# mLSTM layer: scores from the product of the query and key weights, gate weights multiplied through, scores in three passes

## The edit

The host now lays out the transposed query and key weights of a head in two blocks, each with two of the four slices of the inner dimension of both. TensorE multiplies query weights by key weights (`product_of`), a 512 x 512 product for each head, and multiplies the gate weights through both. ScalarE and VectorE split the product into high and low parts. The product is then applied to the latent tokens of x alone (the context has no queries any more), and the result, split again, is multiplied with x itself, as stationary operand, for the scores: three fp32r passes instead of one float32 matmul. The gate sums read x (both parts) and xm. The scale of the keys is applied when the scores are read out. The convolved x has four buffers instead of three, and VectorE's smaller jobs are placed between taps of the convolution.

```diff
+        wq, wk = (blocks(np.asarray(x[n][0, h]).T, 512, 4) for n in ("m_w_q_2", "m_w_k_2"))
+        halves = [np.concatenate([w[:, :, D * j:D * j + D] for w in (wq, wk)], 2) for j in range(2)]
+        seq += [("raw", f"gate{h}", g), ("split", f"qk{h}", np.concatenate(halves))]
         if h < 3:
             seq.append(("split", f"xm{h + 1}", blocks(w_in[:, after])))
-        seq += [("split", f"q{h}", blocks(x["m_w_q_2"][0, h], 512, 4)),
-                ("split", f"k{h}", blocks(x["m_w_k_2"][0, h], 512, 4)),
-                ("raw", f"gate{h}", g)]
...
         for h in range(HM):
+            order += [("qk", h, n) for n in range(4)]
             order += [("xm", h + 1, n) for n in range(8) if h + 1 < HM]
-            order += [(what, h, n) for what, many in (("v", 6), ("q", 8), ("k", 8), ("s", 6)) for n in range(many)]
+            order += [(what, h, n) for what, many in (("v", 6), ("q", 4), ("s", 6)) for n in range(many)]
...
+                def product_of(h):
+
+                    q0, open_bank = firsts[f"qk{h}"][1], []
+                    pe.wait_ge(w_cond, firsts[f"gate{h}"][1] + 1)
+                    if h:
+                        pe.wait_ge(*gates_read_by(h))
+                    for half in range(2):
+                        s = (q0 + half) % SPL
+                        wh, wl = (w[:, s].rearrange("p (k c) -> p k c", k=4) for w in (whi, wlo))
+                        pe.wait_ge(w_split, q0 + half + 1)
+                        for n, w in enumerate((wh, wl)):
+                            for g in range(4):
+                                k = 4 * (g // 2) + 2 * half + g % 2
+                                o = pe.matmul(ps[GW * g:GW * g + GW, 5], gate_w[h % 2][:, GW * k:GW * k + GW], w[:, g].bitcast(F32),
+                                              start=half == 0 and n == 0, stop=half == 1 and n == 1)
+                                if n == 0 and g == 0:
+                                    o.then_inc(w_used, 1)
+                        if half:
+                            o.then_inc(*fold_ready.inc())
+                        for m in range(4):
+                            if half == 0:
+                                open_bank.append(tile_bank())
+                            for k in range(2):
+                                for j, (a, b) in enumerate(((wh, wh), (wh, wl), (wl, wh))):
+                                    o = pe.matmul(ps[:, open_bank[m]], a[:, k, P * m:P * m + P], b[:, 2 + k],
+                                                  start=half == 0 and k == 0 and j == 0, stop=half == 1 and k == 1 and j == 2)
+                            if half:
+                                o.then_inc(*PE.up(acc_ready))
+                    pe.wait_ge(*fold_out.at(h + 1))
+                    for m in range(4):
+                        o = pe.matmul(ps[:, 4, GW * m:GW * m + GW], fold_in[:, P * m:P * m + P], C("fold"), start=True, stop=True)
+                    o.then_inc(*folded.inc())
                 xm_of(0)
                 for h in range(HM):
                     xm = xms[h % 2]
+                    product_of(h)
                     if h + 1 < HM:
                         xm_of(h + 1)
...
                     pe.wait_ge(*PE.need(sem("xc_ready"), 4))
-                    for n in "qk":
-                        block_of(pe, firsts[f"{n}{h}"][1], 0, xch, xcl, 4, 512, tokens=spans, bank_free=bank_free)
-                    pe.wait_ge(*taken("k", h, 7))
...
+                    pe.wait_ge(*taken("qk", h, 3))
+                    for m in range(4):
+                        b = tile_bank()
+                        for k in range(4):
+                            for j, (w, x) in enumerate(((qk_h, xch), (qk_h, xcl), (qk_l, xch))):
+                                o = pe.matmul(ps[:, b], w[:, m, k], x[:, k, LAT], start=k == 0 and j == 0, stop=k == 3 and j == 2)
+                        o.then_inc(*PE.up(acc_ready))
+                    pe.wait_ge(*folded_out.at(h + 1))
                     for b, (t0, nt_) in zip((4, 5), spans):
-                        for j, src in enumerate((qx, kx2, xm)):
+                        for j, src in enumerate((xm, xch, xcl)):
...
+                    pe.wait_ge(*taken("q", h, 3))
                     for s in range(6):
                         b = tile_bank()
                         for m in range(4):
-                            o = pe.matmul(ps[:, b], kx2[:, m, P * s:P * s + P], qx[:, m, LAT], start=m == 0,
-                                          stop=m == 3)
+                            for j, (x, q) in enumerate(((xch, qh), (xch, ql), (xcl, qh))):
+                                o = pe.matmul(ps[:, b], x[:, m, P * s:P * s + P], q[:, m], start=m == 0 and j == 0,
+                                              stop=m == 3 and j == 2)
                         o.then_inc(*PE.up(acc_ready))
...
+                def low_of(what, h, n):
...
+                    at = low_place[what, h, n]
+                    hi, lo = (q[:, :, n] if what == "qk" else q[:, n] for q in (qk_h, qk_l))
+                    dve.wait_ge(*high_made.at(at + 1))
+                    dve.tensor_tensor(lo, ps[:, place[what, h, n] % NACC].rearrange("p (k c) -> p k c", c=P), hi.bitcast(F32),
+                                      ALU.subtract).then_inc(*low_made.inc())
...
                 for h in range(HM):
                     if h == 0:
                         conv(0, 0)
+                        conv(0, 1)
+                        low(0)
+                        conv(0, 2, lambda n: low_of("qk", 0, n))
+                        conv(0, 3)
                         for m in range(1, 4):
-                            conv(0, m)
-                            low(0, m - 1)
-                        low(0, 3)
-                    if h in (1, 2):
-                        value_sums(h)
+                            low(m)
+                    else:
+                        for m in range(3):
+                            low(m)
+                        for n in range(4):
+                            low_of("qk", h, n)
+                        low(3)
                     if h + 1 < HM:
-                        for m in range(3):
-                            conv(h + 1, m)
-                    dve.wait_ge(w_cond, firsts[f"gate{h}"][1] + 1)
+                        conv(h + 1, 0)
+                        conv(h + 1, 1)
+                        if h:
+                            conv(h + 1, 2, lambda s: value_sum(h, s))
+                            conv(h + 1, 3, lambda n: low_of("q", h, n))
+                        else:
+                            conv(1, 2, lambda n: low_of("q", 0, n))
+                    else:
+                        for n in range(4):
+                            low_of("q", h, n)
+                    dve.wait_ge(*gates_made.at(h + 1))
```

More of the change, by code:

```diff
@@ L182, in constants @@
         c["gates"][GW * j + np.arange(16), gate_row[0]] = 1.0
+    c["fold"] = np.where(i[:, None] % GW == np.arange(GW)[None], np.where(i[:, None] < 64, 1.0, 512 ** -0.5), 0.0)
     c["later"] = np.where(i[:, None] <= i[None], 0.0, -1e30)
@@ L2467, in program @@
         xms = [tiles(f"xm{j}", at, shape=[P, 4, TA]) for j, at in enumerate((32, 0))]
-        qx, kx2 = (tiles(n, a, shape=[P, 4, TA]) for n, a in (("qx", 55), ("kx2", 61)))
+        qk_h, qk_l = (tiles(n, a, dt=F32R, shape=[P, 4, 4, P]) for n, a in (("qk_h", 55), ("qk_l", 59)))
         xch, xcl = tiles("xch", 38, dt=F32R, shape=[P, 4, TA]), tiles("xcl", 44, dt=F32R, shape=[P, 4, TA])
-        xcs = [tiles("xc", 50, shape=[P, 2, TA])[:, b] for b in range(2)] + [tiles("xc_third", 6, shape=[P, TA])[:]]
+        xcs = [tiles("xc", 50, shape=[P, 2, TA])[:, b] for b in range(2)] + [
+            tiles(n, a, shape=[P, TA])[:] for n, a in (("xc_third", 6), ("xc_fourth", 63))]
+        fold_in, fold_and_gate = tiles("fold_in", 65, shape=[P, T]), tiles("fold_and_gate", 66, shape=[P, T])
+        folded_w, gate_w = fold_and_gate[:, :P], [fold_and_gate[:, P:], tiles("gate_second", 73, shape=[P, 12 * GW])[:]]
         gacc = tiles("gacc", 53, shape=[P, TA])
@@ L2483, in program @@
         for h in range(HM):
+            order += [("qk", h, n) for n in range(4)]
             order += [("xm", h + 1, n) for n in range(8) if h + 1 < HM]
-            order += [(what, h, n) for what, many in (("v", 6), ("q", 8), ("k", 8), ("s", 6)) for n in range(many)]
+            order += [(what, h, n) for what, many in (("v", 6), ("q", 4), ("s", 6)) for n in range(many)]
         place = {what: j for j, what in enumerate(order)}
+        parted_tiles = [what for what in order if what[0] in ("qk", "q")]
+        low_place = {what: j for j, what in enumerate(parted_tiles)}
+        read_place = {what: j for j, what in enumerate(w for w in order if w not in low_place)}
         phase_start()
         with nc.Block() as block:
-            names = [f"{n}{h}" for n in ("xm", "q", "k", "gate") for h in range(HM)]
+            names = [f"{n}{h}" for n in ("xm", "qk", "gate") for h in range(HM)]
```

(129 more changed lines are left out.)

## The program it belongs to

```python
xconv = silu(conv3x3(xm) + conv_b)
q = einsum('bnhd,hde->bhne', xh, w_q)                      # xh: xconv by heads
k = einsum('bnhd,hde->bhne', xh, w_k) * (DH ** -0.5)
v = xm by heads
gates = (einsum('bhne,rheg->rbng', q, wq_g) + einsum('bhne,rheg->rbng', k, wk_g)
         + einsum('bhne,rheg->rbng', v, wv_g))
# per chunk of the scan, context first, then latent tokens; the context emits nothing:
scores = einsum('bhjd,bhsd->bhjs', qc, kc) * w_intra
num = einsum('bhjs,bhsd->bhjd', scores, vc) + w_prev * einsum('bhvk,bhjk->bhjv', C, qc)
```

## Baseline

| | before |
|---|---|
| median of 2 runs | 2770.32 us (2769.79 to 2770.86) |
| the profiled execution | 2771.85 us, span 2770.1 us |
| mean granted TensorE clock | 0.965 |
| TensorE matmul (PE) busy | 2587.7 us, 93% |
| TensorE weight load (PEld) busy | 2060.2 us, 74% |
| VectorE (DVE) busy | 1365.6 us, 49% |
| ScalarE (ACT) busy | 749.9 us, 27% |
| GpSimd (POOL) busy | 1492.9 us, 54% |
| the stage changed | about 1640 to 2027 us of the span |

### One profiled run, no edit

How to read it: one execution, slowest core, us unless ns; L and a number is a source line. 1 busy time by engine, 2 the same in 40 slices (tenths; PEclk the granted TensorE clock), 3 DMA queues, 4 the chain that set the end, 5 groups by cost and what they waited for, 6 DMA issues and landing times. The chain is left out here.

```text
span 2770.1 us, 36899 instructions
## 1 busy us (share of the span) xinstructions
PE 2587.7 (93%) x15138; PEld 2060.2 (74%) x15138; DVE 1365.6 (49%) x1862; ACT 749.9 (27%) x1407; POOL 1492.9 (54%) x474
## 2 busy tenths in 40 slices
PE   5899878899999999989999979999999999999998
PEld 4677767788887876578888868778666568878787
DVE  7747257775444124557555477254166525231223
ACT  4653411321111123524112123232323423011210
POOL 3663723677776764047777734233254027755574
PEclk9999978999999999999999989999999999999999
DMA  5222226465642221025555222222253326321222
GB/s 236 91 77 69 67 75 256 165 234 219 234 167 81 102 76 61 1 98 193 211 217 222 106 78 84 99 107 83 95 187 115 112 108 244 136 90 61 76 91 76
DMA packets 84047, 353.30 MB, mean 128 GB/s; under 512 B 26680, under 2 KB 38968, under 8 KB 46016
## 3 DMA queue, kind: packets, MB, share of 16 engines
q1 hardware_dynamic: 64752, 233.28, 23.2%
q10 hardware_dynamic: 19152, 117.97, 11.2%
HBM read 316.61 MB, written 34.60 MB: 127 GB/s over the span
## 5 line engine op out<-in xcount | busy, mean ns | idle before, releaser
L492 POOL TENSOR_TENSOR whi<-wraw,con_sb 128x2048 fp32r<-128x2048 f32 x170 | 616.6, 3627 | 1178.7 <-PE ps L548 881.3
L494 POOL TENSOR_TENSOR wlo<-wraw,whi 128x2048 fp32r<-128x2048 f32 x170 | 807.6, 4751 | 13.3
L548 PE MATMUL ps<-hh,whi 128*128 128x512 f32 x952 | 372.4, 391 | 6.1 <-DVE hl L1794 5.0
L548 PE MATMUL ps<-hl,whi 128*128 128x512 f32 x952 | 371.1, 390 | 0.0
L548 PE MATMUL ps<-hh,wlo 128*128 128x512 f32 x952 | 371.0, 390 | 0.0
L548 PEld LDWEIGHTS ps<-hh,whi 128*128 128x128 f32 x952 | 179.1, 188 | 47.8 <-DVE hl L1794 5.4
L2005 DVE TENSOR_TENSOR midl<-rsq,midh 128x512 fp32r<-128x512 f32 x64 | 154.9, 2424 | 114.8 <-ACT midh L1967 114.8
L548 PEld LDWEIGHTS ps<-hh,wlo 128*128 128x128 f32 x952 | 179.1, 188 | 37.3
L548 PEld LDWEIGHTS ps<-hl,whi 128*128 128x128 f32 x952 | 179.1, 188 | 36.6
L548 PE MATMUL ps<-midh,whi 128*128 128x512 f32 x512 | 200.0, 391 | 0.0
L548 PE MATMUL ps<-midh,wlo 128*128 128x512 f32 x512 | 199.9, 390 | 0.0
(11 more groups left out here) (456 smaller groups left out, 5063.3 us busy)
## 6 DMA issues: line engine op xcount, KB each, us to landing
wraw<-wst SPq DMA_DIRECT2D x174, 1024.0 KB, 4.8
cond_w<-wcond ACTq DMA_DIRECT2D x68, 1024.0 KB, 4.8
first_w<-wcond SPq DMA_DIRECT2D x8, 1024.0 KB, 19.1
mod_w<-wcond SPq DMA_DIRECT2D x8, 1024.0 KB, 13.4
d_v<-ssb ACTq DMA_DIRECT2D x4, 1536.0 KB, 5.2
d_s<-ssb ACTq DMA_DIRECT2D x4, 1536.0 KB, 5.5
sld<-d_s SPq DMA_DIRECT2D x4, 1536.0 KB, 7.0
vld<-d_v SPq DMA_DIRECT2D x16, 384.0 KB, 3.5
```

What stands on the lines that cost most here:

```text
L492: pool.tensor_tensor(whi[:, s], wraw[:, f], C("zero").broadcast_to([P, BLK]), ALU.add).then_inc(sem("w_high"), 1)
L494: pool.tensor_tensor(wlo[:, s], wraw[:, f], whi[:, s].bitcast(F32), ALU.subtract).then_inc(w_split, 1)
L548: o = e.matmul(ps[:, b, :nt], w[:, k, mc], x[:, k0 + k, t0:t0 + nt], start=first and k == 0 and j == 0, stop=final and k == nk - 1 and j == 2)
```

## On the chip

The kernel now needs 1.2% less time.

The kernel takes 2737.53 us after the change (2737.53 to 2737.54, 2 runs) against 2770.32 us before: ratio 0.9879, 95% interval 0.9862 to 0.9896, so 1.2% or 33 us faster. The profiled execution has a span of 2735.7 us.

A forecast was written before the change was run, and what follows sets the result against it. TensorE's matmuls, gapless at the full granted clock, were taken to bound the stage. 47 us saved, less some 8 us of waits for splits and 6 us for VectorE, left about 33 us: 2737 us, range 2718 to 2758.

The forecast's parts named there:

- TensorE is the limit, at full clock: In the stage, TensorE's matmuls follow one another without a gap, at the full granted clock, and set its time.
- The work saved, 11.8 us a head, 47 us in all: TensorE, per head: 54.3 us of queries, keys and float32 scores removed, 42.5 us of product, projection, scores, gate weights added.
- The wait for split weights, 8 us over four heads: GpSimd splits a block in 8.4 us, TensorE's half product takes 7.6 us; second half and first xm block wait 1 us each.
- VectorE's low parts and sums between taps, 6 us lost: VectorE parts product and projected x, and sums values, between convolution taps: 1.5 us of waits a head, 6 us.
- a few us: First head: the product fills time in which TensorE would otherwise wait for the first convolutions, worth a few us.
- a wait that did not come: First head: TensorE's new wait for the low parts, set against the gain of a few us; no separate size given.
- The sum: Whole kernel: 47 us saved, some 8 us and 6 us coming back, leaving about 33 us: 2737 us.
- The route to a slower kernel: TensorE waits for all 32 VectorE low parts, 2.5 us each, 80 us: 2803 us; chance of over 2% slower 0.02.

## Looking back

### Why the prediction was right in its sum while two of its terms missed

The main cause of the outcome, 1.2% faster, is that TensorE had less to do in a stage where it is the limit. Over four heads the scores took 67.9 instead of 83.6 us, and what replaces queries and keys would have taken 108.7 instead of 139.7 us without waits for split weights: 46.8 us less. Of this 21 us were lost again around those waits, and 6 us came on top at the transposes for the values, which leaves about the 31.9 us by which the stage became shorter. Putting the scores alone back to float32 brought the time from an estimated 2738.8 us to 2753.4 us; giving both halves of the product one weight block, so that no wait for a split is left, brought it to 2719.2 us.

**TensorE is the limit, at full clock.** The first half is right: its busy time fell by 41 us in the stage and the stage by 32 us, and each part taken away or put back moved the time where no other engine paced it. The second held only in the main: the mean granted clock of the stage was 0.98 before and 0.97 after.

**The work saved, 11.8 us a head, 47 us in all.** Right in its total, though its parts shifted. The scores were put at 20.9 - 16.4 = 4.5 us a head, 18 us; the stage gave 15.8 us, as from start to start the old scores took 20.3 us in the first two heads, less than the busy time that was read, and the new ones 16.6 us. The undisturbed product, read in the kernel that splits only one weight block for it, takes 15.84 us and the projection by it 11.1 us, 26.9 us together, where 26.1 us had been put for both with the gate weights; the small matmuls that turn the gate products, 0.8 us a head, had been left out. Against this the old queries and keys, with the wait behind them, took 34.9 us a head where 33.4 had been put. Taken undisturbed, queries and keys against product and projection give 139.7 - 64.4 - 44.3 = 31.0 us, with the scores 46.8 us, less than a microsecond from the forecast: the deviations cancel.

**The wait for split weights, 8 us over four heads.** This term was mis-sized: it cost 21.0 us, the difference between the four products with the waits and without. Three things were missing. The prediction compared the 8.4 us that GpSimd takes for a block with the 7.6 us that TensorE works on half a product. But the split of the second half's block does not start with the first half: its slot, read to the end 37 us before, is reported free only by the first matmul of the product, so GpSimd, idle for 45 us, starts 1.1 us into the half. Its second step took 5.15 us there, and the halves stand 10.0 us apart. At the first head the weights came late, since the gate weights held one of the two raw slots until ScalarE had copied them: a wait of 6.63 us. And the clock fell behind three of the waits, for most of another 5.8 us. The wait before the first xm block, expected in each head, came only once, 1.4 us.

**VectorE's low parts and sums between taps, 6 us lost.** This term missed in its sign. TensorE waited for none of the low parts, and the transposes for the values cost 19.4 us instead of 25.2. The product of weights needs nothing from the convolution, so it filled the time in which, before, ScalarE was late at the first head (3.5 us) and waited for a store at the last (5.4 us). The prediction had seen the first of these as "a few us", and set it against a wait that did not come. That this part is due to the product's place is argued from the traces; in each of the four experiments, all with the product there, the transposes took 19.4 us too, but no run moved it.

**The sum.** 33 us were forecast, 33 us measured, with 13 us too little for the split and 12 us too little for the gain at the values. The agreement to a microsecond is therefore luck: the two misses had opposite signs and nearly the same size. The range of 40 us is the better measure of what was known.

**The route to a slower kernel**, TensorE waiting for each of 32 low parts held up between taps of the convolution, at 2.5 us each, was not taken: the projection's low parts are made while the projection and the gate sums run, and the trace has no wait of TensorE for them.

### What to carry to other kernels

When work is taken off the engine that sets the pace, look at once at who feeds it: with a ring of two slots the distance between blocks is the producer's time plus the delay until a slot is given up, and as soon as a block's own work is shorter than that, further savings in the block buy little (here 14.8 us of matmuls were worth 3 to 7 us, and 13 to 17 us once the producer was out of the way). Look too at which instruction reports a slot free: if it is the first of the next block, all that lies between the two blocks is lost to the producer, here 37 us. Judge two small terms of opposite sign one by one, in the trace, before a matching total is taken as proof. Work that depends on weights alone may be good filler in front of a step that waits for another engine; here the traces suggest it, with 5.8 us at the transposes.

### What the runs showed of the hardware that was not expected

A wait of TensorE can cost more than its length. Behind the wait of 6.63 us eight float32 records took 1.94 instead of 1.06 us, and over the four products 15.2 us of waits brought 5.8 us more with them, nearly all of it slower matmuls; without the waits the granted clock was 1.00 in all four. Not each wait does it: after 2.38 us at the second head the clock stayed at 1.00, after 2.38 us at the fourth and 2.46 us at the third it fell to its lower level for part of the product (0.91 over the window). Nor does the place decide: with the scores put back to float32 it fell at the second head, after 2.41 us (0.92), and stayed at 1.00 at the third, after 2.48 us. So the length of the wait alone does not say whether the clock falls.

What was known from the trace before held: float32 matmuls of 512 columns take 0.87 us against 0.228 us for one fp32r pass, a ratio of 3.8. The Trainium skill ("FP8 and Floating Point Precision", section "TensorE Precision Notes") says that true float32 makes four passes through the array; the trace agrees, and three passes over split parts are thus the cheaper form, 16.7 against 20.9 us for a head's scores, so long as the split parts exist already.
